# Hybrid attention, scan and expert layers on one core: another order of TensorE's work in the mixing part

## The diff under test

The first layer's raw and scaled scan weights move to buffers of their own, so that each layer has its set. In layer 0 the transposes of the scan weights and the first scan inputs go ahead of the first q/kv projection, and GpSimd builds its first rotation table without waiting for those transposes. In layer 1 the second u projection goes ahead of the spreading of the row scales. On TensorE the scan outputs 0 go behind gates 0 and 1, outputs 1 behind the kv projections, and inputs 4 and 5 between halves of the q and kv projections; gates 6 and 7 go ahead of the attention values 0 and 1. Three of the four chunks of each piece of the GLU's gate half are computed between the attention's last steps (`glu_piece`), and PSUM banks are dealt out anew from there on. ScalarE's and VectorE's orders follow, the low-rank scaling being done after tile 2 (layer 0) or tile 4 (layer 1) and not after tile 5. The diff leaves out the hunks that only index the scan weights by layer.

```diff
@@ -352,11 +352,11 @@
         pos_f = at(19108, TT)
         graw = at(19110, P)
 
-        bbar = (at(8512, 2, STILES, GRP), at(5120, 2, STILES, GRP))
-        btmp = (at(9024, 2, STILES, GRP), at(5632, 2, STILES, GRP))
-        bwide = at(9536, 2, STILES, 2 * GRP)
-        braw = at(11368, 2, STILES, GRP)
-        craw = at(11880, 2, CH_T, 2, NST)
+        braw = (at(0, 2, STILES, GRP), at(11368, 2, STILES, GRP))
+        craw = (at(512, 2, CH_T, 2, NST), at(11880, 2, CH_T, 2, NST))
+        bbar = (at(1536, 2, STILES, GRP), at(5120, 2, STILES, GRP))
+        btmp = (at(2048, 2, STILES, GRP), at(5632, 2, STILES, GRP))
+        bwide = (at(2560, 2, STILES, 2 * GRP), at(9536, 2, STILES, 2 * GRP))
         squared = at(14144, TT, D)
         diag = at(16192, TT, P)
         scale_row = at(16448, SEQ)
...
@@ -697,7 +697,7 @@
             for l in range(DEPTH):
                 lo, hi = turn_tab[:, 0, :, :, :], turn_tab[:, 1, :, :, :]
                 for j in range(STILES):
-                    if j == 0:
+                    if j == 0 and l:
 
                         pool.wait_ge(ssm_wT_psum, upto(l, ssm_wT_psum, 4))
                     if j >= 2:
...
@@ -906,28 +906,30 @@
                     bu_out(0)
                     bu_out(1)
                     qkv_out(0)
+                    bu_out(2)
+                    qkv_out(1)
                 else:
-                    qkv_out(0)
                     b_out()
                     bu_out(0)
+                    qkv_out(0)
                     bu_out(1)
-                bu_out(2)
-                qkv_out(1)
+                    qkv_out(1)
+                    bu_out(2)
                 lora_norm()
+                gate(0)
                 bu_out(3)
-                gate(0)
+                gate(1)
                 gelu_square(0)
-                gate(1)
+                lora_turn()
                 gelu(0)
-                lora_turn()
+                q_out(0)
                 bu_out(4)
-                q_out(0)
                 q_out(1)
+                kv_out(0)
                 bu_out(5)
-                kv_out(0)
                 kv_out(1)
+                qk_square()
                 gelu_square(1)
-                qk_square()
                 bu_out(6)
                 gate(2)
                 gelu(1)
@@ -939,36 +941,36 @@
                 exps(0)
                 gate(5)
                 shares(0)
+                gelu_square(2)
                 exps(1)
                 probsT_out(0)
-                o_out(0)
-                gelu_square(2)
                 shares(1)
                 gate(6)
+                o_out(0)
+                gelu(2)
                 exps(2)
                 probsT_out(1)
-                o_out(1)
-                gelu(2)
                 shares(2)
                 gate(7)
+                o_out(1)
                 exps(3)
                 probsT_out(2)
+                shares(3)
                 o_out(2)
-                shares(3)
+                probsT_out(3)
                 gelu_square(3)
-                probsT_out(3)
+                gelu(3)
                 o_out(3)
-                gelu(3)
 
 
                 for tt in range(TT):
                     act.wait_ge(glu_psum, upto(l, glu_psum, 1 + tt))
-                    act.activation(glu_t[:, tt, :], banks((2, 6)[tt], 2), ACT.Tanh, scale=0.25).then_inc(glu_gate_tanh, 1)
+                    act.activation(glu_t[:, tt, :], banks((0, 6)[tt], 2), ACT.Tanh, scale=0.25).then_inc(glu_gate_tanh, 1)
                 for tt in range(TT):
                     for i in range(2):
                         act.wait_ge(mergedT_psum, upto(l, mergedT_psum, 2 * tt + i + 1))
                         act.activation(hT[:, 4 * i:4 * i + 4, tt * P:(tt + 1) * P],
-                                       bank(4 - 2 * tt + i).rearrange("p (c s) -> p c s", c=4), ACT.Copy).then_inc(mergedT_sbuf, 1)
+                                       bank((4, 0)[tt] + i).rearrange("p (c s) -> p c s", c=4), ACT.Copy).then_inc(mergedT_sbuf, 1)
 
 
                 for tt in range(TT):
...
@@ -1316,16 +1318,19 @@
                     u_out(2)
                     u_out(3)
                 tile(2)
+                if l == 0:
+                    lora_scale()
                 tile(3)
                 tile(4)
+                if l:
+                    lora_scale()
                 tile(5)
                 skip(0)
-                lora_scale()
-                gelu_cube(0)
                 shared_key()
                 tile(6)
+                gelu_cube(0)
+                tile(7)
                 gelu(0)
-                tile(7)
                 tile(8)
                 tile(9)
                 skip(1)
@@ -1359,7 +1364,7 @@
 
 
                 for tt in range(TT):
-                    vbank, abank = ((0, 4), (2, 0))[tt]
+                    vbank, abank = ((2, 4), (0, 6))[tt]
                     if l + 1 < DEPTH:
                         dve.wait_ge(turns_built, l + 1)
                     dve.wait_ge(glu_gate_tanh, upto(l, glu_gate_tanh, tt + 1))
@@ -1377,7 +1382,7 @@
 
                 for tt in range(TT):
                     dve.wait_ge(out_psum, upto(l, out_psum, tt + 1))
-                    STT(out=x[:, tt, :], in0=banks((6, 0)[tt], 2), scalar=0.5, in1=x[:, tt, :], op0=ALU.mult, op1=ALU.add).then_inc(x_mixed, 1)
+                    STT(out=x[:, tt, :], in0=banks((2, 6)[tt], 2), scalar=0.5, in1=x[:, tt, :], op0=ALU.mult, op1=ALU.add).then_inc(x_mixed, 1)
 
                 for c in range(KC):
                     dve.wait_ge(h2T_psum, upto(l, h2T_psum, 2 + c // 4 + 1))
...
@@ -1740,10 +1745,10 @@
                         if hh % 2:
                             last.then_inc(scores_psum, 1)
 
-                def probs_turn(c):
+                def probs_turn(c, heads=(0, 1, 2, 3)):
 
                     hg, qb = CASES[c]
-                    for hh in range(4):
+                    for hh in heads:
                         pe.wait_ge(probs_ready, upto(l, probs_ready, 4 * c + hh + 1))
                         if qb and hh == 2:
                             pe.wait_ge(probsT_sbuf, upto(l, probsT_sbuf, 2 * (c - 1) + 1))
@@ -1823,10 +1828,18 @@
                         last = group(bank(b + i), lambda c: oT[:, c, tt * P:(tt + 1) * P], lambda c: w[:, c, i * 512:(i + 1) * 512], HEADS // 2)
                         last.then_inc(attn_proj_psum, 1)
 
+                def glu_piece(half, tt, b, i, chunks):
+
+                    w = slotA(A_GLU + 1 - half).rearrange("p (c n) -> p c n", c=CH_T)
+                    for c in chunks:
+                        pe.wait_ge(gelu_ready, upto(l, gelu_ready, c + 1))
+                        last = mm(bank(b + i), uT[:, c, tt * P:(tt + 1) * P], w[:, c, i * 512:(i + 1) * 512], start=c == 0, stop=c == CH_T - 1)
+                    return last
+
                 u_proj(0)
+                u_proj(1)
                 if l:
                     spread_scales()
-                    u_proj(1)
                     inputs(0)
                     u_proj(2)
                     inputs(1)
@@ -1835,28 +1848,27 @@
                     inputs(2)
                     qkv_proj(1)
                 else:
-                    u_proj(1)
                     u_proj(2)
                     u_proj(3)
                     spread_scales()
-                    qkv_proj(0)
                     ssm_weights()
                     inputs(0)
+                    qkv_proj(0)
                     inputs(1)
                     qkv_proj(1)
                     inputs(2)
                 inputs(3)
-                outputs(0, 0)
                 gate(0)
                 gate(1)
+                outputs(0, 0)
                 lora_turn()
+                q_up(0)
                 inputs(4)
-                q_up(0)
                 q_up(1)
+                kv_up(0)
+                inputs(5)
+                kv_up(1)
                 outputs(1, 0)
-                inputs(5)
-                kv_up(0)
-                kv_up(1)
                 inputs(6)
                 gate(2)
                 gate(3)
@@ -1869,20 +1881,30 @@
                 gate(5)
                 scores(1)
                 probs_turn(0)
+                gate(6)
                 values(0, 3)
-                gate(6)
                 scores(2)
                 probs_turn(1)
+                gate(7)
                 values(1, 3)
-                gate(7)
                 scores(3)
                 pe.wait_ge(gates_sbuf, upto(l, gates_sbuf, 8))
                 attn_proj(0, 4)
-                probs_turn(2)
+                a_ready(A_GLU)
+                a_ready(A_GLU + 1)
+                pe.wait_ge(bu_sbuf, upto(l, bu_sbuf, STILES))
+                probs_turn(2, (0, 1))
+                glu_piece(1, 0, 0, 0, (0, 1, 2))
+                probs_turn(2, (2, 3))
+                glu_piece(1, 0, 0, 1, (0, 1, 2))
                 values(2, 3)
+                probs_turn(3, (0, 1))
                 outputs(3, 3)
-                probs_turn(3)
```

(49 more changed lines are left out.)

## The computation

```python
def reference(x, positions, ...):
    for l in range(DEPTH):                                  # DEPTH = 2
        h = rmsnorm(x, norm_mix_g[l])
        q_c, kv_c, k_r, u, gates = jnp.split(h @ w_in[l], COL_SPLITS, axis=-1)   # 384, 256, 32, 512, 2048 columns
        y_attn = mla_branch(q_c, kv_c, k_r, ...)            # 8 heads, low-rank q and kv, chunked causal mask
        y_ssm = s5_branch(u, ...)                           # 32 groups x 64 complex states, GELU, GLU
        g = jax.nn.sigmoid(gates).reshape(bsz, seq, 2, D_MODEL)
        merged = g[:, :, 0, :] * y_attn + g[:, :, 1, :] * y_ssm
        x = x + merged @ w_out[l]
        h = rmsnorm(x, norm_ffn_g[l])
        x = x + hier_moe(h, ...)                            # 32 experts, top 1 group, top 2 experts in it
    return x

def s5_branch(u, ...):
    bu = jnp.einsum('blgi,gpi->blgp', uf, b_bar)            # scan inputs
    _, states = lax.associative_scan(_scan_combine, (a, bu), axis=1)
    y = jnp.einsum('blgp,gip->blgi', states, c).real + d_skip * uf      # scan outputs
    vg = jax.nn.gelu(y) @ w_glu
    return vg[..., :D_MODEL] * jax.nn.sigmoid(vg[..., D_MODEL:])
```

## Where the time went without the edit

| | before |
|---|---|
| time, median of 3 runs | 1009.93 us (1001.97 to 1011.19) |
| profiled execution, its own time | 998.0 us |
| its span | 996.2 us |
| TensorE matmul busy | 815.3 us (82%) |
| VectorE busy | 399.8 us (40%) |
| ScalarE busy | 178.2 us (18%) |
| GpSimd busy | 167.8 us (17%) |
| mean granted TensorE clock | 0.913 |
| TensorE's share of the chain that ended last | 41% |
| SyncE's queue's share of that chain | 29% |
| HBM read | 256.27 MB, 258 GB/s over the span |

### Profiler output for the unedited kernel

How to read it: one execution, slowest core, us unless ns; L and a number is a source line. 1 busy time by engine, 2 the same in 40 slices (tenths; PEclk the granted TensorE clock), 3 DMA queues, 4 the chain that set the end, 5 groups by cost and what they waited for, 6 DMA issues and landing times.

```text
span 996.2 us, 10266 instructions
## 1 busy us (share of the span) xinstructions
PE 815.3 (82%) x4032; PEld 401.4 (40%) x4032; DVE 399.8 (40%) x794; ACT 178.2 (18%) x439; POOL 167.8 (17%) x224
## 2 busy tenths in 40 slices
PE   6848898879989966867679979987999896876666
PEld 5524444444454412333146443544444543333132
DVE  5599995603151201110047999653224311110011
ACT  2121234320111100000021223433011100000000
POOL 4354623400000000000053644210001000000000
PEclk9978899999999979887799979989999998887789
DMA  9820422076668999999994213213964799999994
GB/s 276 268 84 1 168 86 85 1 277 232 250 253 344 409 409 409 408 409 409 404 333 159 85 33 139 94 74 121 385 253 173 286 409 409 409 409 409 409 409 181
DMA packets 94163, 258.04 MB, mean 259 GB/s; under 512 B 22352, under 2 KB 24480, under 8 KB 93600
## 3 DMA queue, kind: packets, MB, share of 16 engines
q1 hardware_dynamic: 92800, 257.28, 67.2%
q10 hardware_dynamic: 1312, 0.06, 0.1%
HBM read 256.27 MB, written 1.05 MB: 258 GB/s over the span
## 4 chain that ended last, share of the span: by engine, by line
PE 41%; SPq 29%; DVE 14%; DMA 5%; issue 4%; ACT 4%; PEldq 1%; PEld 1%; POOL 0%; DVEq 0%; ACTq 0%; POOLq 0%
PE psum L1587 22%; SPq L557 19%; SPq L574 6%; PE psum L1923 6%; DMA arena<-in_w_exp_up 5%; SPq L581 3%; SPq L577 2%; PE psum L1984 2%; DVE arena L1279 2%; PE psum L1973 2%; DVE arena L1272 2%; DVE arena L1274 1%; PE psum L1813 1%; PE psum L1796 1%; DVE arena L1275 1%
## 5 line engine op out<-in xcount | busy, mean ns | idle before, releaser
L1587 PE MATMUL psum<-ringA,hT 128*128 128x512 f32 (+1 forms) x384 | 155.3, 562 | 2.3 <-DVE arena L1195 1.5
L1984 PE MATMUL psum<-ringA,arena 128*32 128x512 f32 x640 | 94.5, 746 | 47.8 <-DMA ringA<-in_w_exp_up 46.4
L1587 PE MATMUL psum<-ringA,arena 128*128 128x512 f32 (+1 forms) x240 | 106.0, 601 | 5.3 <-DVE arena L1309 2.9
L708 POOL TENSOR_TENSOR arena<-turn_tab 128x512 f32<-128x512 f32 x64 | 79.4, 1260 | 163.2 <-DVE ringB L1288 143.5
L1587 PEld LDWEIGHTS psum<-ringA,hT 128*128 128x128 f32 x384 | 70.6, 195 | 81.9 <-issue 81.9
L1504 DVE SCALAR_TENSOR_TENSOR arena<-arena,psum 128x256 f32<-128x256 f32 x16 | 6.7, 422 | 234.8 <-ACT arena L995 234.8
L1984 PE MATMUL psum<-arena 128*32 128x512 f32 x384 | 60.9, 791 | 36.5 <-DMA arena<-in_w_exp_up 36.5
L1984 PEld LDWEIGHTS psum<-ringA,arena 128*32 128x32 f32 x640 | 27.1, 133 | 114.6 <-issue 114.6
L1587 PEld LDWEIGHTS psum<-ringA,arena 128*128 128x128 f32 x240 | 47.6, 201 | 61.5 <-issue 57.8
L1973 PE MATMUL psum<-arena 128*128 128x128 f32 x512 | 64.2, 286 | 6.7 <-issue 4.1
L1973 PEld LDWEIGHTS psum<-arena 128*128 128x128 f32 x512 | 61.6, 201 | 19.2 <-issue 19.2
(11 more groups left out here) (251 smaller groups left out, 980.4 us busy)
## 6 DMA issues: line engine op xcount, KB each, us to landing
ringA<-in_w_exp_gate SPq DMA_DIRECT2D x20, 2048.0 KB, 23.6
ringA<-in_w_exp_up SPq DMA_DIRECT2D x20, 2048.0 KB, 23.7
ringB<-in_w_exp_down SPq DMA_DIRECT2D x16, 2048.0 KB, 23.7
ringA<-in_w_in SPq DMA_DIRECT2D x24, 1024.0 KB, 7.8
arena<-in_w_exp_gate SPq DMA_DIRECT2D x12, 2048.0 KB, 23.6
arena<-in_w_exp_up SPq DMA_DIRECT2D x12, 2048.0 KB, 23.6
arena<-in_w_exp_down SPq DMA_DIRECT2D x8, 2048.0 KB, 23.7
ringA<-in_w_glu SPq DMA_DIRECT2D x8, 1024.0 KB, 8.8
```

Source lines behind the costliest of these rows:

```text
L708: pool.tensor_tensor(dst.rearrange("p i (a b) -> p i a b", b=16), a, b, ALU.mult).then_inc(pool_chain, done.add())
L1587: last = mm(dst, lhs(c), rhs(c), start=c == 0, stop=c == n - 1, **kw)
L1984: last = mm(psum[e * SLOT:(e + 1) * SLOT, par, :], gathered[:, c0 + c, e * SLOT:(e + 1) * SLOT], unit[:, e, :, c, :], start=c0 + c == 0, s ...
```

## On the chip

Run time went down by 3.0%.

| | before | after |
|---|---|---|
| time, median | 1005.95 us of 4 runs (999.71 to 1011.19) | 972.32 us of 4 runs (967.71 to 974.31) |
| profiled execution, its own time | 998.0 us | 974.31 us |
| its span | 996.2 us | 972.5 us |
| TensorE matmul busy | 815.3 us | 811.4 us |
| mean granted TensorE clock | 0.913 | 0.917 |

The ratio of after to before is 0.9696, with a 95% interval of 0.9651 to 0.9741; timed once more on another occasion it was 0.9681 (0.9651 to 0.9711). So the change takes off 30 to 34 us. The profiled execution of before (998.0 us) was faster than all four timed runs of before, and that of after was the slowest of its four, so the two traces differ by 23.7 us only, and the parts read from them sum to that.

The account below looks back on a forecast made before the run. VectorE's scan chain was taken to bound the first two thirds of each mixing part, TensorE the rest, the weight stream the experts. About 16 us per layer, 32 in all, 26 kept, gave 984 us, range 973 to 1001.

Parts of the forecast that it names:

- The 6 us held back: Whole kernel: of 32 us summed only 26 kept, as ScalarE's new orders and a denser TensorE, perhaps lower clocked, eat some.
- the attention gains 8 us per layer: Attention, each layer: gates fill 5.0 us of waits and pieces of the GLU's gate some more, about 8 us.
- the new order ahead of the attention gains 8 us per layer at the key turn: Before the attention, each layer: earlier scan and rotated keys let TensorE gain about 8 us at the key turn.
- VectorE was to start its scan 9 us earlier: Layer 0, first scan tile: the 9.28 us q/kv projection leaves its path, so VectorE starts about 9 us earlier.
- VectorE was to wait 3 us: Layer 0, low-rank scaling behind tile 2: squares come from the second q/kv projection, taking back about 3 us.
- TensorE was to be held at the key turn: Layer 0: TensorE reaches the key turn before the rotated keys, some 6 us earlier, and gains about 8 us, not 17.
- the 3.5 counted: Layer 1: the second u projection fills a 4.31 us wait, bringing the scan forward by 3.5 us.
- the slack that was to make 8 us of it: Layer 1, key turn: with what slack VectorE had, the earlier scan gives about 8 us.
- ScalarE, squaring the first GELU quarter first, would hold the low-rank turn: Layer 0: ScalarE squares that quarter before the low-rank turn, which cannot end before the skip, at 88.9 us before.
- what mixing gains reaches the end one for one: Expert part: bound by its weight stream, which starts on buffers mixing frees, so mixing's gain should reach the end fully.
- The rival: ScalarE's fixed order releases low-rank turn and queries late, losing more than filled waits give: about 1022 us; slower by over 1%: 0.03.

## Afterwards

### Why the prediction was right in direction and rough size, and which steps missed

The kernel was forecast at 984 us, from 1009.93, and came out at 972.32, beside 1005.95 for the kernel before: 33.6 us less where 26 had been kept of a sum of 32. As a ratio 0.974 was forecast and 0.9696 (0.9651 to 0.9741) measured; in microseconds the time lies just below the range of 973 to 1001. Direction and rough size held, but none of the terms did: of the two traces' difference the part ahead of the attention has 5.4 us where 16 were counted, attention and GLU have 27.8 us where 16 were counted, and 10.1 us were lost at the output projection, where nothing was. That the total came near is in part luck, as misses of opposite sign made up for each other. The 6 us held back were for ScalarE's new orders and a lower granted clock; the mean granted clock was 0.917 against 0.913.

**Main cause.** In attention and the GLU TensorE no longer waits. This stretch, from the end of the turn of queries and keys (the key turn) to the end of the second attention projection, took 94.7 us in layer 0 before and takes 80.7 now, and 94.5 and 80.7 in layer 1. TensorE was idle in it for 58.08 + 36.62 - 47.24 - 36.51 = 10.95 us and is idle for 80.65 - 52.88 - 27.14 = 0.63 us; the rest of the 14 us is TensorE's own work, 83.75 us before and 80.02 after, at a granted clock of 0.95 to 0.97 before and 1.00 after. With only the new order from the first attention scores on, the kernel took 979.26 us against 1002.46, a ratio of 0.9766 (0.9720 to 0.9811); with only the new order ahead of the first scores 997.45 us, 0.9949 (0.9905 to 0.9992).

**Step: "the attention gains 8 us per layer".** The place was right, the size was not: 14.0 and 13.8 us. TensorE was taken to be nearly always busy here; in layer 0 it was busy for 83.75 of 94.7 us, and in the attention, up to the last attention values, for 47.24 of 58.08 us, 81%. The prediction counted the 5.0 us of waits ahead of the values and some of the shorter ones. It missed that all waits in the stretch add to 10.95 us, and that the engine's own work shortens when they go. The last gate piece had taken 8.09 us in layer 0 and 9.77 us in layer 1, behind such waits, and takes 7.03 now. The Trainium skill, in "TensorE: Matmul & The Clock Gate", Part 1, has the array at 1.2 or 2.4 GHz by how busy it has been; the granted clock rises to 1.00 here, which agrees.

**Which part of it.** The gates ahead of the attention values and ScalarE's order are the part that pays. With the pieces of the GLU's gate half moved back behind the attention, the stretch took 83.4 us, so some 11.3 of the 14.0 us remained, and the kernel took 966.03 us, 0.9642 (0.9598 to 0.9687), no slower than with them (0.9696, and 0.9681 when timed again). The gates and ScalarE's order were not tried apart, and the pieces were not tried with the output projection's weights loaded in time.

**Step: "the new order ahead of the attention gains 8 us per layer at the key turn".** It missed. Up to the end of the key turn the traces differ by 1.5 us in layer 0 and 3.9 us in layer 1, and this half alone was worth 5.0 us. In layer 0 what the step left out is what GpSimd's early table costs VectorE:

- VectorE was to start its scan 9 us earlier and started 3.2 us earlier. GpSimd now builds its first table while VectorE scales the scan weights, and two-input operations of 0.42 us took 0.94 to 1.16. With GpSimd's wait for the transposed scan weights put back and nothing else changed, they took 0.42, the scan began at 36.74 us (9.2 us earlier than before), and the key turn ended at 143.75 us, 8.9 us earlier than before where the whole change has 1.5: about the 8 us counted. The kernel took 966.34 us, 0.9637 (0.9588 to 0.9686); this interval overlaps that of the whole change, so the gain of the whole program is not clear of the noise, though the spans of the two traced executions differ by 7.3 us. The Trainium skill, "SBUF — State Buffer", in the section on its two sides, has VectorE and GpSimd share one pair of ports as an exclusive lock, which a VectorE operation with two SBUF inputs needs against a GpSimd operation that reads SBUF; the trace agrees in that these operations took about twice as long while GpSimd worked.
- VectorE was to wait 3 us for ScalarE's squares of the low-rank parts and waited 6.42 us. With GpSimd's wait put back it waited 0.49 us, so this cost came with the early table too.
- TensorE was to be held at the key turn, and was, for 3.51 us; the turn then took 7.13 us at a granted clock of 0.61, where before it had taken the 5.6 us between 147.0 and 152.6 at 1.00. With GpSimd's wait put back the hold (3.47 us) and the long turn (7.17 us) stayed.

In layer 1 the scan began 3.9 us earlier, counted from the end of the expert part, close to the 3.5 counted, and the rotated keys were complete 3.3 us earlier. What missed is the slack that was to make 8 us of it. VectorE's last work on the rotated keys before:

```profile
626.52 0.42 DVE L1242 TENSOR_TENSOR arena<-arena 128x256 f32<-128x256 f32 x1
```

It ended at 626.94 us, and TensorE began to turn the keys at 628.53: a slack of 1.6 us. The turn then took 6.40 us where it had taken 5.64, at a granted clock of 0.73 and not 1.00.

The prediction did see that ScalarE, squaring the first GELU quarter first, would hold the low-rank turn: TensorE waits 6.05 us there in layer 0.

**Step: "what mixing gains reaches the end one for one".** For the expert part this is right: 217.1 us before and 217.2 after in layer 0. But mixing does not keep its own gain. The output projection needs 4.2 MB of weights; their loads sit in one queue behind and among those of expert weights, and this queue starts when the last scan output is done (200.6 us). The first half is issued at 201.5 us, though its buffer is free from 182 us on (in the kernel that has it ahead in the queue it was issued at 182.08), and the second by 216.9. From 200.6 us on 12.6 MB are asked for, which at the mean 377 GB/s up to 235.8 us take 33 us, and the last of them, the second half, lands at 235.8. Before, TensorE came at 249.1 and found the weights there. Now it is ready at about 233.3, waits 2.59 us and then multiplies slowly, 16.9 us at a granted clock of 0.83 for what takes 14.0 at 1.00, and 5.2 us of the stretch's gain are given back; in layer 1 4.9 us. With the first half of these weights queued ahead of the expert loads, both waits went, both projections took 13.97 us, and the kernel took 963.07 us against 969.17 for the whole change beside it. The Trainium skill, "DMA: Bandwidth & Descriptors", in the section on queues, rings and completion order, has each DMA engine consume descriptors in ring order; the trace agrees, as the second half landed last, at 235.8 us, and the expert load issued ahead of it at 230.4.

**Why the total came out nevertheless.** In the traces, both layers together: 5.4 us from ahead of the attention and 27.8 from attention and GLU, less 10.1 at the output projection, and 0.7 in layer 1's experts make 23.8 us, the 23.7 us between the spans. The forecast had 16, 16 and 0, less the 6 us held back. The further 7 to 10 us by which the medians differ more than the two traced executions are not explained by parts; the traced execution of before was faster than every timed one.

**The rival.** That ScalarE's fixed order would cost more than the filled waits give, at 1022 us, did not happen: its hold in the low-rank turn cost 6.05 us of TensorE's time ahead of a key turn at which TensorE still had to wait 3.51 us for VectorE. No sum stood behind the 1022 us.

### What to carry to other kernels

Sum all waits of the engine in a stretch, small ones too, and look at the granted clock of the work behind them: long independent matmul groups put ahead of the waits, with ScalarE's order to match, gave 14 us per layer, where the large waits alone were 5. Before work is moved up in front of a step, ask what that step releases: pieces that filled waits on TensorE delayed the last scan output, the DMA queue behind it and the next weights, and gave no gain here. When one engine is given an early start, check who works at that moment; here starting a table early made another engine's operations twice as long, and the step behind them came 6 us later than with the table held back.

### What was not expected of the hardware

- VectorE operations with two inputs in SBUF (128x256, float32), in the scaling of the scan weights, took 0.94 to 1.16 us while GpSimd ran two-input operations, and 0.42 us with GpSimd waiting. The slowdown reaches the scan tiles too, where the product with 512 columns takes 1.54 us beside GpSimd and 0.68 without it.
- Behind a wait of some 2.6 us TensorE's next work can be slower, by as much again as the wait. After the 2.59 us wait for weights the output projection took 16.9 us, at a granted clock of 0.83, and in another execution, after 2.28 us, 17.05 us at 0.82, against 13.97 at 1.00 without the wait; but in layer 1 of that other execution it took 13.97 us at 1.00 after 2.50 us. So the second cost comes in some cases only, and what decides it is not shown.
